# A samples' tile worked on among the prompt tiles, one product at the first level, and whole blocks in a combine

**Profile.** The page is one execution under the profiler, slowest core; times in us unless marked ns, Lnnn a source line. Parts: engine busy times, 40 slices in busy tenths (PEclk is TensorE's granted clock), DMA queues, the critical chain, the costliest instruction groups (busy, mean ns, idle before and its releaser), DMA issues.

```text
span 2389.9 us, 35218 instructions
## 1 busy us (share of the span) xinstructions
PE 2197.9 (92%) x14373; PEld 1583.1 (66%) x14373; DVE 471.5 (20%) x1120; ACT 387.9 (16%) x812; POOL 90.1 (4%) x166
## 2 busy tenths in 40 slices
PE   8997888998999989988788879999999999999996
PEld 5763568666776757645587669964899458738743
DVE  2234116332000023332253340000100010000002
ACT  2114522202000031144222120000000000000002
POOL 0000310000000000003100000000000000000000
PEclk8999979899999999998898989999999999989998
DMA  8536880532333234368701028786587759997991
GB/s 302 158 115 244 293 310 8 181 124 65 120 120 116 91 94 122 121 252 307 242 1 41 36 108 297 270 294 242 207 292 262 297 184 396 394 352 271 349 399 61
DMA packets 217524, 486.14 MB, mean 203 GB/s; under 512 B 15072, under 2 KB 94636, under 8 KB 211218
## 3 DMA queue, kind: packets, MB, share of 16 engines
q1 hardware_dynamic: 203570, 437.10, 51.3%
q0 software_dynamic: 13792, 46.74, 6.0%
HBM read 474.81 MB, written 8.98 MB: 202 GB/s over the span
## 4 chain that ended last, share of the span: by engine, by line
PE 77%; DVE 8%; DMA 5%; ACT 4%; issue 2%; SPq 1%; POOL 0%; POOLq 0%; DVEq 0%; ACTq 0%
PE ps L756 20%; PE ps L835 17%; PE ps L902 9%; PE ps L799 4%; PE ps L872 3%; PE ps L946 2%; PE ps L1125 2%; PE ps L922 2%; PE ps L1042 2%; PE ps L815 2%; DMA ring<-in_moe_w_down_dram 2%; DMA ring<-in_moe_w_up_dram 1%; PE ps L740 1%; PE ps L750 1%; PE ps L1143 1%
## 5 line engine op out<-in xcount | busy, mean ns | idle before, releaser
L835 PE MATMUL ps<-region,ring 128*128 128x224 f32 (+1 forms) x2816 | 435.8, 315 | 6.1 <-DMA ring<-in_moe_w_up_dram 6.1
L835 PEld LDWEIGHTS ps<-region,ring 128*128 128x128 f32 x2816 | 423.7, 191 | 26.4 <-issue 26.3
L756 PE MATMUL ps<-hT,ring 128*128 128x320 f32 x1472 | 397.0, 433 | 5.3 <-ACT hT L1470 5.3
L756 PEld LDWEIGHTS ps<-hT,ring 128*128 128x128 f32 x1472 | 279.4, 190 | 121.9 <-ACT hT L1470 5.9
L902 PE MATMUL ps<-ring,big 128*128 128x512 f32 (+1 forms) x528 | 234.6, 600 | 6.3 <-DMA ring<-in_moe_w_down_dram 6.3
L902 PEld LDWEIGHTS ps<-ring,big 128*128 128x128 f32 (+1 forms) x528 | 94.2, 182 | 138.4 <-issue 132.5
L2233 DVE TENSOR_TENSOR big<-hT,ps 128x896 f32<-128x896 f32 (+3 forms) x24 | 19.8, 827 | 490.6 <-PE ps L835 490.6
L750 PE MATMUL ps<-mean,onesm 128*128 128x128 f32 x684 | 97.8, 299 | 4.0 <-ACT ctmp L1551 1.7
L750 PEld LDWEIGHTS ps<-mean,onesm 128*128 128x128 f32 x684 | 90.6, 211 | 9.1 <-ACT ctmp L1551 2.7
L799 PE MATMUL ps<-big,ring 128*128 128x320 f32 x352 | 95.3, 433 | 1.0 <-DVE big L2207 1.0
L872 PE MATMUL ps<-ring,region 128*32 128x256 f32 (+2 forms) x960 | 86.9, 418 | 0.0
(11 more groups left out here) (345 smaller groups left out, 2096.1 us busy)
## 6 DMA issues: line engine op xcount, KB each, us to landing
ring<-in_moe_w_up_dram SPq DMA_DIRECT2D x144, 1024.0 KB, 7.9
ring<-in_moe_w_down_dram SPq DMA_DIRECT2D x80, 1024.0 KB, 9.6
ring<-in_ada_w_dram SPq DMA_DIRECT2D x48, 1024.0 KB, 7.1
region<-in_cache_v_dram SPq DMA_DIRECT2D x128, 256.0 KB, 5.0
ring<-in_w_in_dram SPq DMA_DIRECT2D x28, 1024.0 KB, 5.3
ring<-in_moe_w_up_dram SPq DMA_DIRECT2D x32, 768.0 KB, 5.9
ring<-in_dense_w_up_dram SPq DMA_DIRECT2D x22, 1024.0 KB, 5.1
region<-in_cache_k_dram POOLq DMA_DIRECT2D x64, 256.0 KB, 3.7
```

The costliest lines, as they stand in the source:

```text
L756: m = mm(ps[:, b + o, 0:n], w[:, k, o * P:(o + 1) * P], rhs[:, k, 0:n], start=(first and k == 0), stop=(last and k == nk - 1))
L835: m = mm(ps[:, 2 * part + t // 2, 256 * (t % 2):256 * (t % 2) + n], w[:, kk, t * P:(t + 1) * P], XE[:, k, t0:t0 + n], start=(k == 0 and t ...
```

**Starting point.**

- runs: 2398.3, 2398.7, 2401.49 us; median 2398.7
- profiled execution: 2391.51 us; span of its instructions 2389.9 us
- TensorE busy: 2197.9 us (92% of the span)
- VectorE, ScalarE, GpSimd busy: 471.5, 387.9, 90.1 us
- mean granted TensorE clock: 0.959 of full speed
- DMA: 486.14 MB, 203 GB/s over the span
- chain that ended last: 77% TensorE, 8% VectorE, 5% DMA, 4% ScalarE

**Task.**

```
G = cumsum(g); decay = exp(tril(G_i - G_j))
lmat = strict_tril(beta * (k k^T) * decay)
sol  = (I + lmat)^-1 [v*beta , k*beta*exp(G)]          # triangular solve
v_new = u - w S ;  o = (q exp(G)) S + (q k^T decay) v_new
S = S * exp(G_last) + (k exp(G_last - G))^T v_new       # per chunk; the samples have their own S
mix = concat(o_attention, o_delta) @ w_out ; x = layernorm(ALPHA*x + g1*mix)
```

**Modification.**

1. *Order.* `outputs(0)`, `outputs(1)`, `prepare(2)`, `levels((2,))`, `outputs(2)` become one `all_outputs` on TensorE and ScalarE and a matching order on VectorE. The samples' gates, products and keys go between the prompt tiles' steps, their levels behind the second prompt tile's outputs and around the products with their states. Tables and PSUM banks are moved so that the three tiles don't collide (tile 2's tables lie in `hT`, tile 0's where `Ss` will be loaded).
2. *State load.* GpSimd issues it once tile 0's state update is done.
3. *First level.* X is the identity there, so P = LM, XT = I - LM is written from the mask, and X = I - P from one product; the copy of P and the two other products of level 0 are gone, and so are the two copies of the identity.
4. *Fills.* Those between steps are fewer (2, 2, 7, 3, 2, 3, 3, 2); the 14 ahead of the samples' tile and those in its levels are gone; 10 remain ahead of the output projection.
5. *Output projection.* Its first chunk waits for the mix, and the second chunk for the last state update; the samples' mix comes before the last two heads' updates.
6. *Combine.* All blocks have 128 rows; the rows behind the last one are zeroed once (`frow[:, 1:3]`) and the gate table's columns each time.

```diff
@@ GpSimd
-                pool.wait_ge(s_gor, 3 * l + 2)
-                pool.wait_ge(s_mB, 3 * l + 2)
+                pool.wait_ge(s_gSc, 34 * l + 1)
                 pool.dma_start(Ss, st_delta[l].rearrange("s h k v -> k s h v")).then_inc(s_S0, 16)
@@ TensorE, combine
-  m = mm(ps[:, k, 0:NTOK], frow[0:nr, r, k * P:(k + 1) * P], GT[0:nr, r, :], ...)
+  m = mm(ps[:, k, 0:NTOK], frow[:, r, k * P:(k + 1) * P], GT[:, r, :], ...)
@@ TensorE, levels: v = 0 multiplies the mask by the identity; second products only for v > 0
+                            if v == 0:
+                                X_ = ident.rearrange("p (o t) -> p o t", o=1).to_broadcast([P, H, P])
...
-                        for x, T in enumerate(tiles):
+                        for x, T in enumerate(tiles if v else ()):
@@ TensorE, outputs (each new function issues what outputs(T) and prepare(2) issued)
+                def meanwhile(ks, n):
+                    if l == 0:
+                        for k in ks:
+                            ada_rows(1, 0, k, 6)
+                    if l or not ks:
+                        fill(n, 6)
+                def all_outputs():
+                    prompt_right(0)
+                    sample_gates()
+                    meanwhile((0,), 2)
+                    turn_right(0)
+                    sample_products()
+                    new_values(0)
+                    sample_keys()
+                    meanwhile((1,), 2)
+                    prompt_out(0)
+                    meanwhile((2, 3), 7)
+                    prompt_right(1)
+                    norm_sum(0, 4)
+                    meanwhile((4,), 3)
+                    turn_right(1)
+                    meanwhile((5,), 2)
+                    new_values(1)
+                    meanwhile((6,), 3)
+                    prompt_out(1)
+                    pe.wait_ge(s_gE, 3 * l + 3)
+                    sample_level(0, 1)
+                    norm_sum(1, 4)
+                    sample_level(1, 1)
+                    pe.wait_ge(s_S0, 16 * (l + 1))
+                    pe.wait_ge(s_kq, l + 1)
+                    ...                                   # products with the states
+                    m.then_inc(s_kqS, 1)
+                    sample_level(1, 2)
+                    meanwhile((7,), 3)
+                    pe.wait_ge(s_kqc, l + 1)
+                    pe.wait_ge(s_gSc, 34 * l + 2)
+                    ...                                   # right side of the samples
+                    sample_level(2, 1)
+                    turn_right(2)
+                    sample_level(2, 2)
+                    if l == 0:
+                        ada_turn(1, 0, 7)
+                    new_values(2)
+                    fill(2, 1)
+                    ...                                   # outputs, then states; norm_sum(2, 7) ahead of head 2
-                fill(14, 0)
-                pe.wait_ge(s_mB, 3 * l + 2)
...
                 fill(10, 0)
                 pe.wait_ge(s_mB, 3 * (l + 1))
                 for c in range(4):
+                    if c == 1:
+                        pe.wait_ge(s_gSc, 34 * l + 34)
@@ ScalarE
+                    right_rows(0)
+                    value_rows(0)
+                    decays(2)
+                    out_squares(0)
+                    decayed_keys(2)
+                    out_rstd(0)
+                    right_rows(1)
+                    value_rows(1)
+                    out_squares(1)
+                    sample_level(1)
+                    out_rstd(1)
+                    act.wait_ge(s_kqS, l + 1)
+                    A(Rsb, ps[:, 1:3, :].rearrange("p b n -> p (b n)"), ACT.Copy).then_inc(s_kqc, 1)
+                    if l == 0:
+                        mod_rows(1, 0, 6)
+                    sample_level(2)
+                    right_rows(2)
+                    value_rows(2)
+                    out_squares(2)
+                    out_rstd(2)
@@ VectorE, masks and level 0
-                    V.tensor_copy(c3(X_, nt)[0:nt], idb)
-                    V.tensor_copy(c3(XT_, nt)[0:nt], idb)
                     link(V.tensor_tensor(c3(LT_, nt)[0:nt], c3(LT_, nt)[0:nt], c3(bbs_, nt)[0:nt], ALU.mult))
                     level_mask(T, 0)
+                    dve.wait_ge(s_lm, 17 * l + (15 if T == 2 else T + 1))
+                    V.tensor_tensor(c3(XT_, nt)[0:nt], idb, c3(LM_, nt)[0:nt], ALU.subtract)
+                    if v == 0:
+                        dve.wait_ge(s_g1, i0 + 1)
+                        V.tensor_tensor(X_, idb, c3(ps[0:nt, LEVEL_BANKS[T][0], :], nt), ALU.subtract).then_inc(s_g2c, 1)
+                        dve.wait_ge(s_g2c, i0 + 1)
+                        level_mask(T, 1)
+                        return
@@ VectorE, order
                 right_side(0)
+                decay_sums(2)
                 prompt_state(0)
                 right_side(1)
-                mix(0)
-                prompt_state(1)
-                mix(1)
-                prepare(2)
-                levels((2,))
+                first_masks(2)
                 ...                                       # keys and queries packed for the states
+                mix(0)
+                sample_level(0)
+                prompt_state(1)
+                sample_level(1)
+                mix(1)
                 right_side(2)
+                sample_level(2)
                 sample_states()                           # mix(2) now inside it, ahead of head 2's update
-                mix(2)
@@ VectorE, experts
+                    end = P * len(places(ci, cj)[4])
+                    if what == 1 and N < end:
+                        m = V.memset(table[:, :, N:end], 0.0)
...
+                    if i == 0:
+                        V.memset(frow[:, 1:3, :], 0.0)
```

More of the change, by code:

```diff
@@ L1258, in levels @@
                 def levels(tiles):
[L1260 to L1263, removed]
+                    nt, w = P, len(tiles)
+                    for v in range(7):
                         for x, T in enumerate(tiles):
-                            i0 = 17 * l + (14 if T == 2 else 0) + w * v + x
+                            i0 = 17 * l + w * v + x
                             LM_, X_ = c3(PREP[T][8], nt), c3(PREP[T][9], nt)
[L1267 to L1270, removed]
+                            if v == 0:
+                                X_ = ident.rearrange("p (o t) -> p o t", o=1).to_broadcast([P, H, P])
+                                if x == 1:
+                                    fill(16, 7)
                             pe.wait_ge(s_lm, i0 + 1)
@@ L1299, in levels @@
                             m.then_inc(s_g2, 1)
-                def outputs(T):
-                    c0, nt = TILES[T]
[L1303 to L1336, removed]
-                        for h in range(H):
-                            m = mm(ps[:, 1, h * P:h * P + nt], Sp[:, h, :], kT[:, h, :], start=True, stop=True)
@@ new lines, in sample_products, with sample_keys @@
+                def sample_products():
+                    for h in range(H):
+                        mm(half(7, h), kS[:, h, :], kS[:, h, :], start=True, stop=True)
+                    for h in range(H):
+                        mm(half(7, H + h), kS[:, h, :], qS[:, h, :], start=True, stop=True)
+                def sample_keys():
+                    pe.wait_ge(s_gGc, 3 * l + 3)
+                    for h in range(H):
+                        m = tr(ps[0:NS, 5, h * P:(h + 1) * P], kS[:, h, :], ident)
+                    m.then_inc(s_gK, 1)
@@ L1339, in outputs, with prompt_right @@
+                def prompt_right(T):
+                    c0, nt = TILES[T]
+                    if T == 1:
+                        pe.wait_ge(s_gSc, 34 * l + 1)
+                    for h in range(H):
+                        m = mm(ps[:, 1, h * P:(h + 1) * P], Sp[:, h, :], pB[:, 4 + h, c0:c0 + nt], start=True, stop=True)
                     m.then_inc(s_gR, 1)
-                    if l == 0 and smp:
-                        ada_turn(1, 0, 7)
-                    between(0, 4 if smp else 7)
@@ L1376, in outputs @@
-                    if not smp:
-                        between(3, 4)
-                    elif l == 0:
-                        pe.wait_ge(*mods(1))
-                    pe.wait_ge(s_goq, n + 1)
-                    mm(ps[:, 7, 0:H * nt], onesm[:], sG[:, 0:H * nt], start=True, stop=True).then_inc(s_gos, 1)
+                    for h in range(H):
+                        m = mm(ps[:, 3, h * P:(h + 1) * P], c3(kd_, P)[:, h, :], c3(vn, P)[:, h, :], start=True, stop=True)
+                    m.then_inc(s_gS, 1)
@@ L1727, in _ @@
                 act.wait_ge(s_mA, H * (l + 1))
[L1728 to L1734 removed]
+                all_outputs()
                 ln_post(4 * l + 1, l, 0)
```

328 lines of the change are left out of this document (199 added, 129 removed).

**Estimate beforehand.** Bound: a chain of dependent steps across engines in the state stage. Stages -49.3, clock +8, load +3, first level -8.0, combine -15.1 sum to -61.4 us: 2330 profiled, 2337 on the median's scale, range 2320 to 2362.

**After the run.** The edit saved 2.3% of the run time.

| | before | after |
|---|---|---|
| median of four runs | 2398.5 us | 2340.38 us (2338.22 to 2346.18) |
| ratio after to before | | 0.977, 95% interval 0.974 to 0.980 |
| profiled execution | 2391.51 us | 2342.24 us |
| mean granted TensorE clock | 0.959 | 0.961 |

The kernel became 58 us faster by the medians, against a forecast of 61 (2337 us, range 2320 to 2362). The two profiled executions lie only 49.3 us apart, since the one of before is 7 us faster than its median.

What follows compares the result with a forecast made beforehand.

Steps and rivals of the forecast that it cites:

- The stage order: First right side to output projection: 76.1 to 52.5 us in layer 0, 75.7 to 50.0 in layer 1, gain 49.3.
- The prompt parts: The two prompt tiles' stretch of the stage, with samples' steps put between: 22.6 us in layer 0, 21.0 in layer 1.
- a sign of being wrong: Tile 1's outputs later than 23 us, with ScalarE or VectorE holding a prompt step behind a samples' one.
- the load in layer 0: State load sharing DMA with weights in layer 0: between 0 and 12 us late, cost taken as 3 us.
- the products with the states: Step in the samples' tail behind the prompt outputs: 3.2 us, from a row of 3.62 at the low clock.
- The clock in the tail: Samples' tail: one stretch at the low clock in each layer, cost 4 us a layer, 8 in all.
- The rival without a low stretch: No low clock in the tail and the load in time: 11 us more gain, 2326 us; chance 0.17.
- First level: Preparation of prompt tiles and level 0: gain 4.0 us a layer, 8.0 in all; levels 1 to 6 unchanged.
- the preparation's 1.36 us: Two identity copies leave each prompt tile's preparation, so tile 1's first product comes 1.36 us earlier.
- The 2.6 behind it: From tile 1's first product to level 1's: 6.22 us becomes 3.6, gain 2.6 a layer.
- The slower rival: Clock falls at level 0 and stays low to the output projection: 60 us a layer, 2457 us; chance 0.02.
- Combine: Whole blocks gain 15.1 us: third combine 11.0, its pack 1.2, fourth combine 2.9; none lost to DMA.

Runs made afterwards that it cites:

- run with fills: Changed kernel with four more fills in the samples' tail in each layer, and in layer 1 three ahead of the new values: 2337.87 us.
- the two runs with fills: Changed kernel with more fills in the samples' tail, 2337.87 us; changed kernel with four more on either side of tile 1's first product, 2342.08 us.
- the last run: Changed kernel with four weight loads held, more fills in tail, levels and ahead of two waits, none at the stage's end: 2326.44 us, ratio to before 0.970.

**Why the prediction was right, and where it was not.**

*The stage order* was the right mechanism, and right in size. The forecast with its clock and load was 59.5 and 54.0 us; 57.6 and 52.8 were measured. The prompt parts came to 23.3 and 21.2 us, 22.6 and 21.0 forecast. Layer 0's lies just beyond the 23 us that the prediction named as a sign of being wrong, but neither ScalarE nor VectorE held it: TensorE was busy for 22.96 of these 23.34 us. The load was issued 13 us behind the first right side, not 11. Of the costs, the load in layer 0 came 1.2 us late, not 3, and the products with the states took 1.9 us, not 3.2, which I had shortened too little from a row at the low clock.

*The clock in the tail* was taken at 4 us a layer for one stretch, with the state products ending it: layer 1's run with fills gives 3.6. The clock fell not at VectorE's mask, as before, but behind the right side, where layer 1 has two waits of 0.83 and 0.60 us and layer 0 the first of them. In three of the four stages of the two runs with fills it fell at other places too. The rival without a low stretch needed more fills than the change has, and its stages are those of the last run.

*First level*: the preparation's 1.36 us came as 1.38 in layer 0 (tile 1's first product at 373.11 us). The 2.6 behind it were 2.9 at the full clock (6.22 us against 3.37) but 1.6 in the changed kernel's profile: TensorE, with two of each tile's three products gone, waits twice for VectorE, and there its clock falls for 3.4 us, as it did in five of sixteen such stages. The slower rival named that place; the stretch covers the products of level 1 and ends with them, so it costs 1.2 us where it comes and not 60.

*Combine*: this is the step that failed. "None of it is lost to DMA: its share is 0.03 from 2144 to 2164, so the ring is full long before the next pair starts, and would still be full 12 us earlier." The window was the wrong one. The bulk of the loads ends 12 us behind the combine's start in both kernels; a combine of 19.84 us ends after them, one of 8.87 before. The kernel before, during the first 12 us of its third combine:

```profile
2132.29:2144.30 12.01, 12.01 (x21) 4.65 (x22) 2.27 (x5) 0.00 (x0) 0.00 (x0) 0.60 1.02 387
```

What TensorE lacks then is not weights but its own next instructions, whose wait the slow combine had covered. In the kernel before, the first block came at 2143.9 us, and the pack's first product stands at 2152.13, where the combine ends; DMA from 2140 to 2150 us in 40 slices shows the second and third block at 2147.0 and 2148.5:

```profile
GB/s 401 385 360 385 385 393 385 385 385 369 401 377 385 385 377 344 139 123 90 49 49 49 25 8 0 0 0 0 66 0 0 0 0 0 66 0 0 0 0 0
...
q8 instruction: 3, 0.05, 2.2%
```

The prediction had no term for this wait; of the 12.2 us, 3.5 were left. The fourth combine, with no pair behind it, gave its 2.9.

*Given back elsewhere*: 5.5 us between the stages and the first pack, where nothing was changed. Part of it is the clock of the norms, which has either level in either kernel: behind layer 1's projection a sum of squares (L744, before the change L740) took 6.21 us after and 4.58 before, at the same wait of 1.68 us, and in the kernel before alone the sums of L731 took 4.62 us in layer 0 and 6.26 in layer 1. So this is scatter and no cost of the change, as far as these runs show. That the medians agree with the forecast to 4 us is then partly chance: 8.7 us missing at the third combine, 1.4 in the levels and these 5.5 stand against 3.2 more from the stages, and against the 9 us by which the medians lie further apart than the profiled executions. On the scale of the profiled executions the forecast was 2330 us and 2342 came.

*Left open.* In front of pair 4 the pack starts 3.3 to 4.4 us behind the third block of instructions, even with DMA idle, and in front of pairs 2 and 3 of the changed kernel 0.2 us behind the second; no run tells why, nor why that branch has a block more. That the low clock falls at one short wait in one execution and at another in the next is only described here. The first level was not run alone, nor the new order without its fewer fills.

**What to carry to other kernels.**

When a slow stretch of TensorE is made shorter, ask what was arriving under it: look at DMA within the stretch and not behind it, and count the engine's own instructions at a branch among what arrives. A load burst that is not needed yet can be held until the branch is through; here that was worth 9.5 us from the first pack to the fourth combine, where the faster combines with their gap had given 6.4. Ahead of a short wait in a chain of dependent steps, fills no longer than the wait are free and can keep the clock up, but with one wait covered the fall can come at another. Where the clock falls in one execution and not in the next, compare several executions of the same code before fills are given the credit.

**What the runs showed that I had not expected.**

- TensorE's instructions cross the same DMA as the weights: two blocks of 0.016 MB came 7.9 and 9.0 us behind the third combine's start with the weights held, 11.7 and 11.8 at the end of them, and 15 and 16 with 20 fills ahead of the branch.
- The clock fell behind waits of 0.60 to 1.2 us with TensorE busy on either side, and in the next execution stayed up through the same waits: at the first level's waits of 1.09 and 0.89 us it fell in five stages of sixteen. In layer 0 of the changed kernel it stayed at 1.00 through two waits of 1.2 us for the masked keys, and in the run with fills in the levels it fell among dense prompt steps.
